# Reordering ScalarE, VectorE and TensorE work where two stages of a two-block network meet

## The diff under test

ScalarE and VectorE split weight pieces 2 and 3 of the next stage at other places of the post handovers, VectorE makes the low half (0, 0) ahead of the additions of tile 1, TensorE takes pieces 0, 1 and 2 of tile 0 ahead of tile 1's transposes and piece 3 behind them, and tile 1's first weight piece is used for both column halves before the others. The multiplication by the gain of (1, 0) waits for the product instead of its squares, and the squares write their unread output into bank 2. For the handovers into mix0 and ab, the order of turns, splits, gates and additions changes too. The unread products go from 8 to 4 at three handovers and from 12 to 0 at the one into ab.

```diff
--- before.py
+++ after.py
@@ -364,9 +364,9 @@
                 return used, 2 * (first_slot[prev] + dict(PARTS)[prev])
             return after(f"{prev}.acc{t}{b}")
-        def act_squares(act, src, total, t, b, done):
-
-            nc.scalar.activation(cut(nrm, t, b), src, ACT.Square, scale=float(D) ** -0.5, accum_out=total[:, 2 * t + b:2 * t + b + 1])\
+        def act_squares(act, src, total, t, b, done, dump=None):
+
+            nc.scalar.activation(cut(nrm, t, b) if dump is None else dump, src, ACT.Square, scale=float(D) ** -0.5, accum_out=total[:, 2 * t + b:2 * t + b + 1])\
                 .then_inc(*steps.did("act", done))
         def act_between(act, prev, X):
@@ -374,7 +374,11 @@
             def product_squares(t, b):
                 act.wait_ge(*product_ready(prev, t, b))
-                act_squares(act, bank(2 * t + b), row_sums(prev)[0], t, b, f"{prev}.ps{t}{b}")
+                dump = cut(nrm, t, b)
+                if X and (t, b) == (1, 0):
+                    act.wait_ge(*after(f"{prev}.p10"))
+                    dump = bank(2)
+                act_squares(act, bank(2 * t + b), row_sums(prev)[0], t, b, f"{prev}.ps{t}{b}", dump)
                 if b == 0:
                     act_first_half(act, prev, "ps", t)
@@ -398,15 +402,18 @@
                 product_squares(0, 1)
                 act_rstd(act, prev, "ps", 0)
                 if X:
+                    first_pieces(split_hi, act, X, (2,))
                     squares(0, 0)
                     squares(0, 1)
                     act_rstd(act, X, "ss", 0)
                 product_squares(1, 0)
                 product_squares(1, 1)
+                if X:
+                    turn(0, 0)
                 act_rstd(act, prev, "ps", 1)
                 if X:
-                    turn(0, 0)
                     turn(0, 1)
+                    first_pieces(split_hi, act, X, (3,))
                     squares(1, 0)
                     squares(1, 1)
                     act_rstd(act, X, "ss", 1)
@@ -421,12 +428,15 @@
                 if prev == "ple":
                     gate(1, 0)
                 first_pieces(split_hi, act, X, (2,))
-                if prev != "ple":
+                if X == "ple":
                     squares(1, 0)
                 turn(0, 0)
+                if X == "mix0":
+                    squares(1, 0)
+                turn(0, 1)
                 if prev == "ple":
                     gate(1, 1)
-                turn(0, 1)
+                    first_pieces(split_hi, act, X, (3,))
                 if X == "ple":
                     squares(1, 1)
                     act_rstd(act, X, "ss", 1)
@@ -437,7 +447,8 @@
                     return
                 if prev == "ple":
                     squares(1, 0)
-                first_pieces(split_hi, act, X, (3,))
+                else:
+                    first_pieces(split_hi, act, X, (3,))
                 squares(1, 1)
                 if prev != "ple":
                     act_rstd(act, X, "ss", 1)
@@ -463,7 +474,7 @@
                 squares(1, 1)
                 act_rstd(act, X, "ss", 1)
             if X:
-                if X in ROWS_FIRST:
+                if X in ROWS_FIRST and not post:
                     first_pieces(split_hi, act, X, (2, 3))
                 turn(1, 0)
                 turn(1, 1)
@@ -514,7 +525,10 @@
             def product_gain(t, b):
                 g = gain_of(dve, POST[prev])
-                dve.wait_ge(*after(f"{prev}.ps{t}{b}"))
+                if X and (t, b) == (1, 0):
+                    dve.wait_ge(*product_ready(prev, 1, 0))
+                else:
+                    dve.wait_ge(*after(f"{prev}.ps{t}{b}"))
                 nc.vector.tensor_tensor(cut(nrm, t, b), bank(2 * t + b), g[:, b * BANK:b * BANK + BANK], ALU.mult)\
                     .then_inc(*steps.did("dve", f"{prev}.p{t}{b}"))
@@ -533,7 +547,8 @@
                     dve.wait_ge(*after(f"{prev}.p{t}{b}"))
                     last = nc.vector.scalar_tensor_tensor(hh, cut(nrm, t, b), row_sums(prev)[1][:, t:t + 1], hh, ALU.mult, ALU.add)
                 else:
-                    gated(t, b)
+                    if (t, b) != (1, 0):
+                        gated(t, b)
                     dve.wait_ge(*after(f"ple.m{t}{b}"))
                     last = nc.vector.tensor_tensor(hh, hh, cut(sgm, t, b), ALU.add)
                 last.then_inc(*steps.did("dve", f"{prev}.h{t}{b}"))
@@ -555,24 +570,46 @@
                 add(0, 0)
                 add(0, 1)
                 if X:
+                    first_pieces(split_lo, dve, X, (2,))
+                product_gain(1, 0)
+                if X:
                     normed(0, 0)
                     normed(0, 1)
-                product_gain(1, 0)
                 product_gain(1, 1)
+                if X:
+                    turn(0, 0)
                 add(1, 0)
                 add(1, 1)
                 if X:
-                    turn(0, 0)
+                    turn(0, 1)
+                    first_pieces(split_lo, dve, X, (3,))
+                    normed(1, 0)
+                    normed(1, 1)
+                    turn(1, 0)
+                    turn(1, 1)
+                return
             elif X in TILE_FIRST:
                 add(0, 0)
                 add(0, 1)
                 normed(0, 0)
                 normed(0, 1)
-                add(1, 0)
-                first_pieces(split_lo, dve, X, (2,))
-                turn(0, 0)
-                add(1, 1)
-                turn(0, 1)
+                if prev == "ple":
+                    gated(1, 0)
+                    turn(0, 0)
+                    first_pieces(split_lo, dve, X, (2,))
+                    turn(0, 1)
+                    add(1, 0)
+                    add(1, 1)
+                else:
+                    add(1, 0)
+                    if X == "mix0":
+                        turn(0, 0)
+                        first_pieces(split_lo, dve, X, (2,))
+                    else:
+                        first_pieces(split_lo, dve, X, (2,))
+                        turn(0, 0)
+                    add(1, 1)
+                    turn(0, 1)
                 if X != "mix0":
                     first_pieces(split_lo, dve, X, (3,))
                 normed(1, 0)
@@ -629,7 +666,7 @@
             for b in range(2):
                 pe_turn(pe, X, 1, b, turn_bank(X, 1, b), nrm, f"{X}.n1{b}")
-        IDLE_TURN = {"ffn1": 0, "ffn2": 8, "hg": 8, "ffn3": 8}
+        IDLE_TURN = {"ffn1": 0, "ffn2": 4, "hg": 4, "ffn3": 4}
         IDLE_TURNED = {}
         IDLE_BANK = {"hg": (6, 2)}
@@ -668,12 +705,8 @@
                     piece(1, k)
                 return
             if piece and X not in ROWS_FIRST:
-                if X == "ab":
-                    pe_idle_products(pe, 6, 4)
                 pe.wait_ge(*after(f"{X}.xl00"))
                 piece(0, 0)
-                if X == "ab":
-                    pe_idle_products(pe, 6, 4)
                 piece(0, 1)
                 pe.wait_ge(*after(f"{X}.xl01"))
                 piece(0, 2)
@@ -682,6 +715,18 @@
                 pe.wait_ge(*after(f"{X}.xl00"))
                 piece(0, 0)
                 piece(0, 1)
+                if prev in POST:
+                    pe.wait_ge(*after(f"{X}.xl01"))
+                    piece(0, 2)
+                    pe_turn_second(pe, X)
+                    piece(0, 3)
+                    wait_turned(pe, X, 0)
+                    piece(1, 0)
+                    piece(1, 1)
+                    wait_turned(pe, X, 1)
+                    piece(1, 2)
+                    piece(1, 3)
+                    return
                 pe_turn_second(pe, X)
                 pe.wait_ge(*after(f"{X}.xl01"))
                 piece(0, 2)
@@ -728,7 +773,10 @@
             rest = [n for n in range(len(parts)) if n not in split]
             order = [(0, b, n) for b in range(2) for n in split]
             order += [(0, b, n) for n in rest for b in range(2)] if X in ("ffn2", "ffn3") else [(0, b, n) for b in range(2) for n in rest]
-            order += [(1, b, n) for b in range(2) for n in range(len(parts))]
+            if X in POST and following:
+                order += [(1, b, 0) for b in range(2)] + [(1, b, n) for b in range(2) for n in range(1, len(parts))]
+            else:
+                order += [(1, b, n) for b in range(2) for n in range(len(parts))]
             waited = set()
             for at, (t, b, n) in enumerate(order):
                 if turned and at in (0, 2 * len(parts)):
```

## What the kernel has to compute

```python
def first_block(...):
    h = h + 0.5 * swiglu(rmsnorm(h, ...), ...)             # ffn0
    h = h + concat([attention, gated_linear]) @ w_out      # mix0, mix0o
    h = h + 0.5 * swiglu(rmsnorm(h, ...), ...)             # ffn1
    h = h + sigmoid(rmsnorm(h, ...) @ ple_w_gate) * emb    # ple
def second_block(x, ...):
    for layer in range(2):
        u = rms_norm(x, norm_gains[layer, 0])
        mix = ab_mixer(u, ...) if layer == 0 else hgrn2_mixer(u, ...)   # ab, abo / hg, hgo
        x = x + rms_norm(mix, norm_gains[layer, 1])
        u = rms_norm(x, norm_gains[layer, 2])
        ff = conv_ffn(u, ...)                                           # ffn2 / ffn3
        x = x + rms_norm(ff, norm_gains[layer, 3])
```

## Baseline

| | |
|---|---|
| median of 3 runs | 1265.52 us (1262.09 to 1265.63) |
| profiled execution, its time | 1262.27 us |
| profiled execution, its span | 1260.4 us |
| TensorE products busy | 1239.7 us, 98% |
| VectorE busy | 850.6 us, 67% |
| ScalarE busy | 665.4 us, 53% |
| mean granted TensorE clock | 0.996 |
| TensorE waiting for the low halves of transposed rows (L313) | 4.5 us in 9 waits, 1.1 us the longest |
| unread products (L639) | 61, of which 44 after the start of the program |

### Its profile

How to read it: one execution, slowest core, us unless ns; L and a number is a source line. 1 busy time by engine, 2 the same in 40 slices (tenths; PEclk the granted TensorE clock), 3 DMA queues, 4 the chain that set the end, 5 groups by cost and what they waited for, 6 DMA issues and landing times. The chain is left out here.

```text
span 1260.4 us, 19315 instructions
## 1 busy us (share of the span) xinstructions
PE 1239.7 (98%) x7502; PEld 1092.8 (87%) x7502; DVE 850.6 (67%) x1129; ACT 665.4 (53%) x956; POOL 50.9 (4%) x76
## 2 busy tenths in 40 slices
PE   8999999999999999999999999999999999999998
PEld 7888888887888888799988799999899887999997
DVE  5555448788555546756967776666878997766666
ACT  5444436565444436646521665544766657654455
POOL 0400000010000000101300100000000000000000
PEclk9999999999999999999999999999999999999999
DMA  9965554324655554654221565565462325555620
GB/s 334 278 227 176 178 195 155 134 80 155 226 189 177 176 181 146 201 184 134 101 67 36 185 209 174 181 200 200 152 216 102 133 73 196 177 191 200 200 100 34
DMA packets 139413, 209.67 MB, mean 166 GB/s; under 512 B 9924, under 2 KB 101314, under 8 KB 139344
## 3 DMA queue, kind: packets, MB, share of 16 engines
q1 hardware_dynamic: 136224, 199.39, 47.3%
q0 software_dynamic: 2832, 8.74, 2.6%
q10 hardware_dynamic: 288, 0.59, 0.1%
HBM read 207.64 MB, written 1.05 MB: 166 GB/s over the span
## 5 line engine op out<-in xcount | busy, mean ns | idle before, releaser
L282 DVE TENSOR_TENSOR wlo<-raw,whi 128x1024 fp32r<-128x1024 f32 x380 | 443.1, 1209 | 38.9 <-ACT whi L277 38.4
L277 ACT ACTIVATE whi<-raw 128x1024 fp32r<-128x1024 f32 x380 | 376.2, 1042 | 47.9 <-PE psum L292 45.8
L290 PE MATMUL psum<-whi,xh 128*128 128x512 f32 (+1 forms) x704 | 277.5, 394 | 6.2 <-DVE xl L313 4.5
L292 PE MATMUL psum<-whi,xl 128*128 128x512 f32 (+1 forms) x704 | 271.0, 385 | 0.0
L291 PE MATMUL psum<-wlo,xh 128*128 128x512 f32 (+1 forms) x704 | 270.5, 384 | 0.0
L290 PE MATMUL psum<-xh,whi 128*128 128x256 f32 (+1 forms) x936 | 266.3, 285 | 0.0
L291 PE MATMUL psum<-xl,whi 128*128 128x256 f32 (+1 forms) x936 | 265.4, 284 | 0.0
L292 PE MATMUL psum<-xh,wlo 128*128 128x256 f32 (+1 forms) x936 | 265.4, 284 | 0.0
L291 PEld LDWEIGHTS psum<-xl,whi 128*128 128x128 f32 (+1 forms) x936 | 179.5, 192 | 1.0
L290 PEld LDWEIGHTS psum<-xh,whi 128*128 128x128 f32 (+1 forms) x936 | 179.4, 192 | 1.1
L292 PEld LDWEIGHTS psum<-xh,wlo 128*128 128x128 f32 (+1 forms) x936 | 179.4, 192 | 0.2
(11 more groups left out here) (329 smaller groups left out, 1192.5 us busy)
## 6 DMA issues: line engine op xcount, KB each, us to landing
raw<-in_ffn_w_up SPq DMA_DIRECT2D x132, 512.0 KB, 5.2
raw<-in_ffn_w_down SPq DMA_DIRECT2D x88, 512.0 KB, 4.4
raw<-in_ffn_w_gate SPq DMA_DIRECT2D x44, 512.0 KB, 4.5
raw<-in_c_w_in SPq DMA_DIRECT2D x32, 512.0 KB, 4.6
raw<-in_ab_w_in SPq DMA_DIRECT2D x28, 512.0 KB, 4.8
raw<-in_w_in SPq DMA_DIRECT2D x18, 512.0 KB, 4.8
raw<-in_w_out SPq DMA_DIRECT2D x8, 512.0 KB, 4.1
raw<-in_ple_w_gate SPq DMA_DIRECT2D x8, 512.0 KB, 4.2
```

Of the source, the lines that this page charges most:

```text
L277: nc.scalar.activation(hi, r, ACT.Copy).then_inc(hi_done, 1)
L282: nc.vector.tensor_tensor(lo, r, hi.bitcast(F32), ALU.subtract).then_inc(lo_done, 1)
L290: nc.tensor.matmul(pe_out, sh, mh, start=start, stop=False, skip_group_check=True)
L292: return nc.tensor.matmul(pe_out, sl, mh, start=False, stop=stop, skip_group_check=True)
```

## Measured

Change in run time: -0.29%.

The changed kernel takes 1261.12 us (median of 19 executions, 1256.63 to 1265.44), the kernel before 1265.0 us (19 executions beside it, 1260.96 to 1265.63). The ratio is 0.9971, with a 95% interval of 0.9960 to 0.9983: 3.9 us faster by the medians.

A forecast was written before the change was run, and what follows sets the result against it. TensorE, busy for 98% of the span, was taken to set the time. Gains of 3.6 us at three handovers and perhaps 0.4 us at the first mixer's sum to 4 us, giving 1261 us, between 1257 and 1265.5.

The forecast's parts named there:

- three handovers: Into ffn2, hg and ffn3: first products start sooner, about 1.1 to 1.3 us at each, 3.6 us in all.
- the low half ahead of the other tile's additions: At the handover into ffn3, the first low half can start near 1064.6, about 1.4 us sooner.
- the third piece of tile 0: After the handover, 1.37 us of TensorE products now cover tile 1, which follows a little later; 0.1 us charged.
- The charge for the splits: Splitting weight piece 2 earlier falls into waits ScalarE (1.0 us) and VectorE (1.22 us) have anyway; 0.2 us charged.
- Tile 1 cost: Second tile follows a little later at the handover, covered by a third piece of tile 0; 0.1 us charged.
- The first mixer's 0.4 us: The handover into mix0 gives perhaps 0.4 us.
- I expect nothing there: Into the second block's first mixer (ab): twelve unread products go, but the second piece's low half ends at 534.6; no gain.

## Review

### Why the prediction came out where it did

The prediction was 1261 us, and 1261.12 us was measured against 1265.0 us. The main cause is the one it named, but the sum came out even because two terms were missized in opposite directions and one cost was not in it. That the median hit the number is luck in part: nine of the 19 executions are at 1258.12 us or below, eight at 1262.73 or above, and the median is one of the two between.

**Main cause: three handovers start their products 1.43 us sooner each.** At the handovers into ffn2, hg and ffn3, the time from the last product of the old stage to the first of the new one fell from 4.09 to 2.66 us (4.08 to 2.66, 4.31 to 2.88). With the kernel before changed at these three places alone, the span was 1254.9 us in the execution whose mean granted TensorE clock was 0.999 of full speed; at that clock the changed kernel has 1254.8 and the kernel before 1259.2, 4.4 us more. With the three places put back and the rest of the change left in, the span was that of before, 1260.5 us at 0.996.

**Both halves of it are needed.** The prediction said that the low half ahead of the other tile's additions gives the start, and that the third piece of tile 0, ahead of tile 1's transposes, covers a tile 1 that comes later. That was right. With the transposes taken after two pieces again, TensorE waited 0.90 to 1.00 us for tile 1's normed rows at each place, and the span at 0.999 was 1259.0 us. With the low half after the additions again, the first product waited 1.57 to 1.68 us for it, and the span was 1259.6. The kernel before has 1259.2, so each of the two without the other gives 0.2 us at most. Of the rest of the change at these places, the earlier splits, the order of tile 1's weight pieces and four unread products in place of eight, none was undone by itself, so what each of them adds is not shown. By the rows, eight unread products would end about 1 us after the first product now starts at ffn3 (1068.01 + 2.09 = 1070.10 us against 1069.10), an estimate.

**The three handovers were sized too low.** The prediction let the first product start when both high halves of tile 0 were done, 1.4 us sooner, and took off 0.2 us for the early splits and 0.1 us for tile 1: 1.1 to 1.3 us, 3.6 us at three places. The charge for the splits was right: at the handovers into ffn2 and ffn3 the first transposes begin 0.49 us after the start of the last product instead of 0.30, 0.19 us later. But the low half needs only its own high half, not the second one (at the handover into ffn3 it starts at 1068.36 us, ahead of the second high half at 1068.55), so at those two places 1.62 us are gained and 1.43 us are left; at the one into hg the transposes begin no later (0.52 us both times) and the start is 1.43 us sooner. Tile 1 cost less than 0.1 us (transposes of 1.03 to 1.11 us instead of 1.03). The three give 4.3 us at their first products.

**The first mixer's 0.4 us did not come.** The prediction gave the handover into mix0 that much. Its first product starts 0.5 us sooner, but TensorE then waits 0.33 us at the fourth piece for its split, and the product behind tile 1's transposes starts at 205.67 us instead of 205.75. With only the parts at mix0 and ab, no gain shows at equal clock (1260.4 to 1260.7 us against 1260.5).

**The step that failed: "I expect nothing there" at the handover into ab.** The prediction let the twelve unread products there go without gain or cost. The timing was as said: the low half of the second piece decides, and that piece's product starts at 534.69 us, 0.03 us later than before. But the twelve unread products had kept TensorE busy. Without them it idles 1.28 and 1.96 us there, and in the profiled execution the granted clock then reads 0.81, 0.67 and 0.84 in the three stretches of 10 us from 530 to 560 us, where the kernel before has 1.00. The 16-column products that follow start 0.21 us apart instead of 0.11. Of the changed kernel's 19 executions eight had a mean clock of 0.992 or 0.993, with spans of 1260.9 to 1263.7 us; at 0.997 it spans 1256.0. With only the parts at mix0 and ab it was 8 of 12 executions, and the time was 1.0018 of that of before (1.0003 to 1.0032). The Trainium skill, "TensorE: Matmul & The Clock Gate", section "What's actually happening", states that the array's clock is gated between 1.2 and 2.4 GHz by how busy it has recently been, and that the same kernel can differ between executions since the watching does not start with the kernel; the 0.21 and 0.11 us and the mean clocks from 0.992 to 0.999 agree.

The counts tie these low clocks to the unread products. With the twelve in place, in three kernels, the one before among them, none of 70 executions had a mean clock of 0.993 or less (0 of 52 before, 0 of 12 of the changed kernel with the products back, 0 of 6 with the three handovers alone). Without them it was 25 of 66. They are not the whole story. The kernel before, with them, had a mean clock of 0.994 in 17 of its 52 executions, and its own trace shows 0.94 and 0.89 from 590 to 610 us, where the changed kernel's has 0.72 and 0.94 from 600 to 620. With them back in the changed kernel, the profiled execution still had 0.92 and 0.91 from 530 to 550 us and 0.67 from 600 to 610, six of 12 executions were at 0.994 against two of 19, and the median was 1260.72 us, not clearly below 1261.12. In the kernel before, taking them out changed the time by a ratio of 1.0002. Without the twelve, low clocks came in 23 of 54 executions with the new order at ab and in 2 of 12 with the old one. Whether the new order adds to them, what makes the clock fall near 600 us, and what the median loses by the falls stays open; the new order at ab with other fillings of its waits wasn't tried.

So 4.4 us of work were saved, nearly all at three handovers, and the medians, 3.9 us apart, show about half a microsecond less, as the clock falls in some executions of either kernel and not in others.

### What to carry to other kernels

When a wait is taken out of a chain that feeds two tiles, look at what the second tile's work now waits for: here the earlier low half and the third piece ahead of the transposes were worth 4.4 us together and next to nothing apart. Here the twelve unread products at ab, which end before the wait that they fill, cost no time: taking them out of the kernel before changed it by a ratio of 1.0002, and in the changed kernel executions with a lower clock came with it. Where executions spread, sort them by their granted clock before comparing medians: here a difference that was hidden in a spread of 9 us came out as 4.4 us at 0.999, at 0.996 to 0.997 and, within 0.1 us, at 0.994.

### What was not expected of the hardware

In the changed kernel, two idle times of TensorE of 1.28 and 1.96 us, with 1.6 us of products between them and narrow products behind, were followed by a clock that still read 0.84 in the stretch from 550 to 560 us, though TensorE was busy for all of 540 to 560 us. In the kernel before the clock read 0.94 and 0.89 from 590 to 610 us, though TensorE was busy for all of 550 to 610 us and the clock had read 1.00 up to 590. The same program spanned between 1254.8 and 1263.7 us, with mean clocks from 0.999 down to 0.992: 8.9 us for 0.007 of clock, more than any of the edits moved the span at equal clock (4.8 us at most).
